# Splitting a matmul's 544 token columns 256 + 288 and shifting the weight slots in memory

## The chip, the core and the metric

The kernel runs on one core of a Trainium2 chip. The metric is device time in microseconds (us), the median of several runs. One core has a matrix engine (TensorE: PE in the profile, with its weight loads shown apart as PEld), a vector engine (DVE), a scalar engine (ACT), GpSimd (POOL) and a queue engine that issues the loads from memory (SP). On-chip memory (SBUF) holds operands; products land in PSUM, eight banks of 512 fp32 values in each of 128 partitions.

## What is computed

One inference step of a two-layer decoder trunk, for 512 prompt tokens and 32 sample tokens at once (544 tokens), with fp32 weights. Each layer has a feed-forward block, a mixer (a convolution module in layer 0, gated linear attention, GLA, in layer 1) and a second feed-forward block:

```
def swiglu_ffn(h, w_gate, w_up, w_down):
    return (jax.nn.silu(h @ w_gate) * (h @ w_up)) @ w_down
...
for i in range(DEPTH):
    x = x + 0.5 * swiglu_ffn(rms_norm(x, norm_ffn_pre[i]), ffn_w_gate[i, 0], ffn_w_up[i, 0], ffn_w_down[i, 0])
    h = rms_norm(x, norm_mix[i])
    y, s = conv_module(h, ...) if i % N_MIXERS == 0 else gla_mixer(h, ...)
    x = x + y
    x = x + 0.5 * swiglu_ffn(rms_norm(x, norm_ffn_post[i]), ffn_w_gate[i, 1], ffn_w_up[i, 1], ffn_w_down[i, 1])
return rms_norm(x, norm_final), jnp.stack(new_conv), jnp.stack(new_gla)
```

D_MODEL is 1024 and D_FF 2816. The large products are `h @ w` with 544 rows of `h`.

## The kernel before

Activations lie transposed: 128 features in the partitions, T = 544 tokens along a row. Each operand of a large product is split into a high part and a rest (`xg_hi`, `xg_lo` for normed inputs, `h_hi`, `h_lo` for hidden values, `w_hi`, `w_lo` for weights), and a product is the sum of three: high by high, high weights by low tokens, low weights by high tokens.

The work on the matrix engine comes in two kinds. **Plain units** (lines 676 and 687) produce one block of 128 output features for all 544 tokens: they serve the first feed-forward block of layer 0, the convolution's and GLA's projections and the last feed-forward block. **Fast stages** (lines 824 and 888) do the two feed-forward blocks between the mixers in another way, with weight places of their own (`W_PLACES`). The last block of the last product (line 1953) has its own loop.

A plain unit takes its weights from a ring of four slots (`RING = 4`): SP loads 8 blocks of 128 by 128 weights into `w_raw[r]` (line 582), ACT rounds them into `w_hi[r]` (line 651), DVE forms `w_lo[r]` in the place of `w_raw[r]` (line 661). `slot_products` then runs, for each of the 8 blocks k, the three products, and for each product two matmuls, since 544 columns don't fit in one PSUM bank: columns 0 to 271 into bank 2·pair, columns 272 to 543 into bank 2·pair + 1. Every matmul loads its 128 by 128 weights anew. So a block has six matmuls and a unit 48. `wide_products` does the same for two units at once. Four pairs of banks turn; DVE takes each finished pair out with one instruction of 128x544 that reads `bank_pair(pair)`, two runs of 272 with a gap between them, and then counts `evac`, for which the matrix engine waits before it writes that pair again.

The order of all this is fixed by the program text. What sets the addresses: `xg_hi`, `xg_lo`, `h_hi`, `h_lo` and the ring all start at 128 bytes past a multiple of 512. One slot's two parts are 5,120 bytes each, a multiple of 512. From one block to the next the weights move 640 bytes (`SLOT_W` = 160, of which 128 are used) and the tokens 2,176, both 128 past a multiple of 512. So the distance from a matmul's tokens to its weights, taken modulo 512 bytes, is the same for every k: 0 for the first half of the columns, and 64 the other way for the second half, which starts 1,088 bytes later. In the fast stages the weights move 512 bytes from block to block; the tokens move 2,176 bytes in line 888 and 1,088 in line 824. There the distance changes with k.

Of the kernel before, what the change touches and what calls it, by code (L numbers as in the profile page):

```python
# [34 lines left out]
P = 128  # L35
RING = 4
# [6 lines left out]
def build(nc, x_prompt, x_sample, state_conv, state_gla, norm_ffn_pre, norm_mix, norm_ffn_post, norm_final,  # L43
# [26 lines left out]
    with ctx:  # L70
# [23 lines left out]
        h_lo = sb("h_lo", [P, F, T], F32R)  # L94
        assert XG % 512 == HHI % 512 == HLO % 512
        taken[0] += (128 - taken[0]) % 512
        W_PLACE = (0, 0, 0, 0)
        RING_START = taken[0]
        SLOT_BYTES = SLOT_K * SLOT_W * 4
        w_hi, w_lo, w_raw = [], [], []  # L100
        for r in range(RING):
            start = taken[0] + 2 * r * SLOT_BYTES + W_PLACE[r]
            assert SLOT_BYTES % 512 == 0 and W_PLACE[r] + (SLOT_K - 1) * SLOT_W * 4 + P * 4 <= SLOT_BYTES
            w_hi.append(at(f"w_hi{r}", [P, SLOT_K, SLOT_W], F32R, start))
            w_lo.append(at(f"w_lo{r}", [P, SLOT_K, SLOT_W], F32R, start + SLOT_BYTES))
            w_raw.append(at(f"w_raw{r}", [P, SLOT_K, SLOT_W], F32, start + SLOT_BYTES))
        taken[0] += 2 * RING * SLOT_BYTES
        ta = sb("ta", [P, 2, T])
        TB = taken[0]
        tb = sb("tb", [P, 2, T])  # L110
# [140 lines left out]
        fac = at("fac", [P, H, TT, 3 * G + 1], F32, FAC)  # L251
        st = at("st", [P, H, NB, DV], F32, XG)

        ps = nc.alloc_psum_tensor("ps", [P, 8, 512], F32)
# [410 lines left out]
        def slot_products(pe, n, pair, a_hi, a_lo, nk=SLOT_K, k0=0, kt=SLOT_K, i=0, per=0, ready=None, halfway=None):  # L665

            pe.wait_ge(w_split, n + 1 + per * i)
            r = n % RING
            for k in range(nk):
                if ready is not None:  # L670
                    pe.wait_ge(ready[0], ready[1] + k + 1)
                if halfway is not None and k == nk // 2:
                    halfway()
                for w, a in ((w_hi, a_hi), (w_hi, a_lo), (w_lo, a_hi)):
                    for c in range(2):
                        last = nc.tensor.matmul(  # L676
                            ps[:, 2 * pair + c, 0:HALF], w[r][:, k, 0:P], a[:, k0 + k, c * HALF:(c + 1) * HALF],
                            start=(k0 + k == 0 and w is w_hi and a is a_hi),
                            stop=(k0 + k == kt - 1 and w is w_lo))
            last.then_inc(w_done, 1)  # L680

        def wide_products(pe, n, pairs, a_hi, a_lo, ready, high_ready=None, between=None):

            def products(k, j, parts):
                for w, a in parts:
                    for c in range(2):
                        last = nc.tensor.matmul(  # L687
                            ps[:, 2 * pairs[j] + c, 0:HALF], w[(n + j) % RING][:, k, 0:P], a[:, k, c * HALF:(c + 1) * HALF],
                            start=(k == 0 and w is w_hi and a is a_hi), stop=(k == SLOT_K - 1 and a is a_lo))
# [662 lines left out]
        def dve_ffn(dve, s):  # L1352
# [12 lines left out]
            def up_step(i, p, first=False):  # L1365
                n = s0 + 2 * p
                pair = (u0 + 2 * p) % 4
                dve.wait_ge(w_done, n + 1 + 4 * i)
                nc.vector.tensor_tensor(halves(ta[:, p, :]), bank_pair(pair), halves(rB[:, :]),  # L1369
                                        ALU.mult).then_inc(evac, 1)  # L1370
                if not first:
                    low(dve, n + AHEAD, i, 4)
                dve.wait_ge(w_done, n + 2 + 4 * i)
                nc.vector.tensor_tensor(halves(tb[:, p, :]), bank_pair((pair + 1) % 4), halves(rB[:, :]),  # L1374
                                        ALU.mult).then_inc(evac, 1)
                low(dve, n + 1 + AHEAD, i, 4)
                dve.wait_ge(a_done, s.a0 + p + 1 + 2 * i)
# [25 lines left out]
            def body(i):  # L1403
                for j in range(4):
                    m = j + 4 * i
                    for c in range(3):
                        low(dve, s0 + 12 * i + 3 * j + c + AHEAD)
                    dve.wait_ge(w_done, s0 + 3 * j + 3 + 12 * i)
                    nc.vector.scalar_tensor_tensor(
                        out=halves(x[:, m, :]), in0=bank_pair((u0 + j) % 4), scalar=0.5,  # L1410
                        in1=halves(x[:, m, :]), op0=ALU.mult, op1=ALU.add).then_inc(evac, 1)
                    dve_x_split(dve, s.q + 1, m)

            if s is f11:
                dve.wait_ge(f_gain, 16)

                for m in range(M - 1):
                    for c in range(3):
                        if c == 2:
                            dve.wait_ge(w_done, s0 + 3 * m + 3)  # L1420
                            nc.vector.scalar_tensor_tensor(
                                out=halves(x[:, m, :]), in0=bank_pair((u0 + m % 2) % 4), scalar=0.5,
                                in1=halves(x[:, m, :]), op0=ALU.mult, op1=ALU.add).then_inc(evac, 1)
# [810 lines left out]
        def _(dve):  # L2234
# [62 lines left out]
            for m in range(M):  # L2297
                p = m % 2
                n = pw1.s0 + 2 * m
                dve.wait_ge(w_done, n + 1)  # L2300
                nc.vector.tensor_tensor(halves(tb[:, p, :]), bank_pair(0), halves(rB[:, :]), ALU.mult).then_inc(evac, 1)  # L2301
                dve.wait_ge(w_done, n + 2)
                nc.vector.tensor_tensor(halves(ta[:, p, :]), bank_pair(1), halves(rB[:, :]), ALU.mult).then_inc(evac, 1)
# [36 lines left out]
            for u, m in enumerate(PAIRED):  # L2340
# [9 lines left out]
                elif u == 6:  # L2350
# [1 line left out]
                    dve_pair_low(dve, 0, "C")  # L2352
                dve.wait_ge(w_done, pw2.s0 + u + 1)
                nc.vector.scalar_tensor_tensor(
                    out=halves(x[:, m, :]), in0=bank_pair((pw2.u0 + u) % 4), scalar=par[:, C_BPW2 + m:C_BPW2 + m + 1],
                    in1=halves(x[:, m, :]), op0=ALU.add, op1=ALU.add).then_inc(evac, 1)
# [7 lines left out]

            dve_rsqrt(dve, 5, AUX1, (s_stat, 5))
            dve.wait_ge(w_done, gz.s0 + 1)
            nc.vector.tensor_tensor(halves(zr[:, :]), bank_pair(gpair(gz.u0)), halves(rB[:, :]),
                                    ALU.mult).then_inc(evac, 1)
            low(dve, gz.s0 + AHEAD)
            for j in range(M):  # L2370
                dve.wait_ge(w_done, gv.s0 + j + 1)
                wait(dve, g_tr, j - 1)
                nc.vector.tensor_tensor(halves(ta[:, j % 2, :]), bank_pair(gpair(gv.u0 + j)), halves(rB[:, :]),
                                        ALU.mult).then_inc(evac, 1)
                low(dve, gv.s0 + j + AHEAD)

            def r_unit(j):
                dve.wait_ge(w_done, gr.s0 + j + 1)
                if j >= 2:
                    dve.wait_ge(a_done, gla_a0 + j - 1)  # L2380
                dve.wait_ge(g_tr, M)
                nc.vector.tensor_tensor(halves(ta[:, j % 2, :]), bank_pair(gpair(gr.u0 + j)), halves(rB[:, :]),
                                        ALU.mult).then_inc(evac, 1)
                low(dve, gr.s0 + j + AHEAD)

# [107 lines left out]
            for h in range(H + 1):  # L2493
                if h < H:

                    wait(dve, g_kq, KQ * h)
                    for a, n, c in ((0, SEQ // CH, CH), (SEQ, NB, DEC)):
# [5 lines left out]
                    nc.vector.tensor_tensor(halves(ta[:, 0, :]), bank_pair(kq_pair(2 * h)), halves(rB[:, :]),  # L2503
                                            ALU.mult).then_inc(evac, 1)
                if h:
                    dve.wait_ge(g_ssc, h)
# [3 lines left out]
                if h < H:  # L2510
                    key_steps(h)
                    low(dve, gkq.s0 + 2 * h + AHEAD)
                    dve.wait_ge(w_done, gkq.s0 + 2 * h + 2)
                    nc.vector.tensor_tensor(halves(ta[:, 1, :]), bank_pair(kq_pair(2 * h + 1)), halves(rB[:, :]),
                                            ALU.mult).then_inc(evac, 1)
                if h:
                    core_steps(h - 1, 2)
# [54 lines left out]
            for j in range(M):  # L2572
                if j == M - 1:
                    for m in range(M - 1):
                        dve_x_split(dve, 5, m)
                dve.wait_ge(w_done, gwo.s0 + j + 1)
                nc.vector.tensor_tensor(halves(x[:, j, :]), bank_pair(gwo_pair(j)), halves(x[:, j, :]),  # L2577
                                        ALU.add).then_inc(evac, 1)
                if 2 <= j < 6:
                    sample_states(2 * (j - 2))  # L2580
# [62 lines left out]
```

## Time and profile before

| what | us |
|---|---|
| median of 3 runs | 2067.56 |
| lowest and highest run | 2062.78, 2070.99 |
| the profiled execution | 2061.55 |
| its span, first to last instruction | 2059.8 |
| PE busy in the span | 2016.5 |
| PE's longest single wait | 5.4 |

The profiled execution is 6.0 us under the median. Its span is 1.75 us shorter than its own time. A busy PE in this profile is not PE at its peak: matmuls overlap and their ends are modelled. The time that a matmul really costs in a dense stretch is the distance from its start to the next one's, which is the length of the stretch divided by the number of matmuls in it. The chain that ended last gives both.

### The profile page before, as it was taken

The numbers are of one execution on the slowest core, as the hardware profiler recorded it, in microseconds if no ns is written. First come the engines' busy times: TensorE is split into PE (matmuls) and PEld (weight loads), VectorE is DVE, ScalarE is ACT, GpSimd is POOL, SyncE is SP. The second block draws the span as 40 slices with busy tenths as digits, with TensorE's granted clock in tenths as the row PEclk, the third lists the DMA queues.
The fourth block names the chain that finished last, engine by engine and source line by source line (L and its number), as shares of the span: only waits on it lengthen the run. The fifth ranks groups of instructions, "written<-read, shape, count | busy, mean of one in ns | idle before, by whom it ended". The sixth has DMA issues, their size and how long they took to land.

```text
span 2059.8 us, 37486 instructions
## 1 busy us (share of the span) xinstructions
PE 2016.5 (98%) x15845; PEld 1957.1 (95%) x15845; DVE 1238.5 (60%) x1725; ACT 784.2 (38%) x1219; POOL 96.2 (5%) x116
## 2 busy tenths in 40 slices
PE   8999999999898999999999999999999999999997
PEld 8999999997588999999999999999987999999997
DVE  4575432378678974896898479663556754444322
ACT  5323222232265551554555245332434343222222
POOL 3000001100000000000000000040000300000000
PEclk9999999999999999999999999999999999999999
DMA  5323323255321332333234233232323523323322
GB/s 150 92 85 88 92 86 86 85 151 130 90 77 55 100 112 84 93 100 107 72 93 118 78 93 98 85 96 83 87 57 121 154 84 90 91 82 92 95 85 80
DMA packets 352732, 195.48 MB, mean 95 GB/s; under 512 B 9596, under 2 KB 346718, under 8 KB 352588
## 3 DMA queue, kind: packets, MB, share of 16 engines
q1 hardware_dynamic: 346348, 185.10, 31.2%
q10 hardware_dynamic: 4560, 4.82, 0.8%
q0 software_dynamic: 1696, 3.73, 0.6%
q8 instruction: 96, 1.57, 0.3%
q14 instruction: 32, 0.26, 0.0%
HBM read 177.29 MB, written 8.05 MB: 90 GB/s over the span
## 4 chain that ended last, share of the span: by engine, by line
PE 92%; DVE 4%; ACT 2%; DMA 1%; issue 1%; SPq 0%; DVEq 0%
PE ps L676 50%; PE ps L824 22%; PE ps L888 13%; PE ps L687 2%; PE ps L1672 1%; PE ps L1953 1%; PE ps L1681 1%; DVE w_lo L661 1%; DVE cv L2284 0%; DMA pin<-in_gla_onorm_g 0%; DVE odd_sum L2284 0%; DMA st<-in_state_gla 0%; PE ps L1796 0%; PE ps L1804 0%; PE ps L1929 0%
## 5 line engine op out<-in xcount | busy, mean ns | idle before, releaser
L676 PE MATMUL ps<-xg_hi,w_hi 128*128 128x272 f32 x2000 | 416.1, 289 | 1.1 <-DVE tb L2301 0.7
L676 PE MATMUL ps<-xg_lo,w_hi 128*128 128x272 f32 x2000 | 411.5, 287 | 0.0
L676 PE MATMUL ps<-xg_hi,w_lo 128*128 128x272 f32 x2000 | 411.4, 287 | 0.0
L661 DVE TENSOR_TENSOR w_lo<-w_raw,w_hi 128x1024 fp32r<-128x1024 f32 (+1 forms) x193 | 240.1, 1244 | 153.4 <-ACT w_hi L651 153.3
L651 ACT ACTIVATE w_hi<-w_raw 128x1024 fp32r<-128x1024 f32 (+1 forms) x193 | 200.6, 1040 | 345.6 <-DMA w_raw<-in_ffn_w_down 166.2
L676 PEld LDWEIGHTS ps<-xg_hi,w_hi 128*128 128x128 f32 x2000 | 312.5, 188 | 4.1 <-issue 1.6
L676 PEld LDWEIGHTS ps<-xg_lo,w_hi 128*128 128x128 f32 x2000 | 313.7, 188 | 0.0
L676 PEld LDWEIGHTS ps<-xg_hi,w_lo 128*128 128x128 f32 x2000 | 312.4, 189 | 0.0
L676 PE MATMUL ps<-h_hi,w_hi 128*128 128x272 f32 x852 | 176.5, 288 | 0.6 <-DVE x L2577 0.6
L676 PE MATMUL ps<-h_lo,w_hi 128*128 128x272 f32 x852 | 175.4, 287 | 0.0
L676 PE MATMUL ps<-h_hi,w_lo 128*128 128x272 f32 x852 | 175.2, 287 | 0.0
L676 PEld LDWEIGHTS ps<-h_lo,w_hi 128*128 128x128 f32 x852 | 133.6, 188 | 0.0
L676 PEld LDWEIGHTS ps<-h_hi,w_hi 128*128 128x128 f32 x852 | 132.8, 188 | 0.9 <-DVE x L2577 0.8
L676 PEld LDWEIGHTS ps<-h_hi,w_lo 128*128 128x128 f32 x852 | 133.2, 189 | 0.0
L1374 DVE TENSOR_TENSOR tb<-ps,rB 128x544 f32<-128x544 f32 x44 | 31.8, 724 | 151.8 <-PE ps L676 151.8
L1290 ACT ACTIVATE h_hi<-tb 128x544 f32 (+1 forms) x44 | 29.0, 659 | 154.5 <-DVE tb L1379 154.5
L948 ACT ACTIVATE tb<-ps 128x272 f32<-128x272 f32 x88 | 34.8, 395 | 130.9 <-PE ps L824 130.7
L1175 DVE TENSOR_TENSOR ns<-ps,rB 128x544 f32<-128x544 f32 x32 | 23.1, 722 | 88.2 <-PE ps L888 88.2
L1369 DVE TENSOR_TENSOR ta<-ps,rB 128x544 f32<-128x544 f32 x44 | 31.8, 723 | 58.6 <-PE ps L676 58.3
L1287 ACT ACTIVATE ta<-ta 128x544 f32<-128x544 f32 x44 | 29.1, 661 | 94.3 <-DVE ta L1369 94.3
L824 PE MATMUL ps<-xc_hi,w1a_hi 128*128 128x272 f32 x176 | 52.2, 297 | 6.4 <-issue 3.2
L824 PE MATMUL ps<-xc_hi,w1c_hi 128*128 128x272 f32 x176 | 51.7, 294 | 4.5 <-issue 4.5
(465 smaller groups left out, 4525.0 us busy)
## 6 DMA issues: line engine op xcount, KB each, us to landing
w_raw<-in_ffn_w_gate SPq DMA_DIRECT2D x44, 512.0 KB, 3.7
w_raw<-in_ffn_w_up SPq DMA_DIRECT2D x44, 512.0 KB, 3.7
w_raw<-in_ffn_w_down SPq DMA_DIRECT2D x32, 512.0 KB, 4.0
w_raw<-in_gla_w_in SPq DMA_DIRECT2D x25, 512.0 KB, 3.7
w_raw<-in_conv_w_pw SPq DMA_DIRECT2D x24, 512.0 KB, 4.1
w1a_raw<-in_ffn_w_gate SPq DMA_DIRECT2D x22, 512.0 KB, 3.9
w0a_raw<-in_ffn_w_gate SPq DMA_DIRECT2D x22, 512.0 KB, 3.8
u_shift<-uext SPq DMA_DIRECT2D x112, 66.0 KB, 2.0
```

The lines of the kernel that those rows point to most:

```text
L651: nc.scalar.activation(w_hi[n % RING][:, 0:nk, 0:P], w_raw[n % RING][:, 0:nk, 0:P], ACT.Copy).then_inc(w_high, 1)
L661: nc.vector.tensor_tensor(w_lo[n % RING][:, 0:nk, 0:P], w_raw[n % RING][:, 0:nk, 0:P], w_hi[n % RING][:, 0:nk, 0:P].bitcast(F32), ALU.subt ...
L676: last = nc.tensor.matmul(ps[:, 2 * pair + c, 0:HALF], w[r][:, k, 0:P], a[:, k0 + k, c * HALF:(c + 1) * HALF], start=(k0 + k == 0 and w is ...
L687: last = nc.tensor.matmul(ps[:, 2 * pairs[j] + c, 0:HALF], w[(n + j) % RING][:, k, 0:P], a[:, k, c * HALF:(c + 1) * HALF], start=(k == 0 a ...
L824: last = nc.tensor.matmul(ps[:, bank, 0:HALF], w[:, kw, :], a, start=(k == 0 and t == 0 and number in (1, 5, 2, 4)), stop=(k == KH - 1 and ...
L888: last = nc.tensor.matmul(ps[:, 2 * pair + t, 0:HALF], w[:, k, :], a[b][:, t * HALF:(t + 1) * HALF], start=(b == 0 and w is place.hi and a ...
L948: nc.scalar.activation(dst[:, g % 2, half * HALF:(half + 1) * HALF], ps[:, bank, 0:HALF], ACT.Copy).then_inc(p_snap, 1)
L1175: nc.vector.tensor_tensor(halves(ns[:, :]), bank_pair((u + 2 - 2 * c) % 4), halves(rB[:, :]), ALU.mult).then_inc(d_scaled, 1)
L1287: nc.scalar.activation(ta[:, p, :], ta[:, p, :], ACT.Silu).then_inc(a_done, 1)
L1290: nc.scalar.activation(h_hi[:, 2 * i + p, :], tb[:, p, :], ACT.Copy).then_inc(h_high, 1)
L1369: nc.vector.tensor_tensor(halves(ta[:, p, :]), bank_pair(pair), halves(rB[:, :]), ALU.mult).then_inc(evac, 1)
L1374: nc.vector.tensor_tensor(halves(tb[:, p, :]), bank_pair((pair + 1) % 4), halves(rB[:, :]), ALU.mult).then_inc(evac, 1)
```

## The change

Plain units split their tokens into columns 0 to 255 and 256 to 543. The first part is written to the last 256 values of the first bank, the second to the first 288 of the next bank, so that all 544 results are one run in PSUM, and DVE reads them as one run (`unit_out`) where it read two (`bank_pair`). The four ring slots start 96, 160, 224 and 288 bytes later than before; what lies behind the ring (`ta`, `tb`, `rB`, `acc`, `ident`, `ones`, `par` and smaller ones) moves by 288 bytes. The number of instructions and their order on each engine stay as they are; the fast stages, the statistics and the last block (line 1953) keep their 272 and 272 columns.

```diff
-        W_PLACE = (0, 0, 0, 0)
+        W_PLACE = (96, 160, 224, 288)
...
             start = taken[0] + 2 * r * SLOT_BYTES + W_PLACE[r]
...
-        taken[0] += 2 * RING * SLOT_BYTES
+        taken[0] += 2 * RING * SLOT_BYTES + W_PLACE[-1]
...
+        BANK, SPLIT = 512, 256
...
+        def unit_parts(pair):
+            return ((0, SPLIT, ps[:, 2 * pair, BANK - SPLIT:BANK]), (SPLIT, T, ps[:, 2 * pair + 1, 0:T - SPLIT]))
+        def unit_out(pair):
+            return ps[:, 2 * pair:2 * pair + 2, :].rearrange("p c n -> p (c n)")[:, BANK - SPLIT:BANK - SPLIT + T]
...
                 for w, a in ((w_hi, a_hi), (w_hi, a_lo), (w_lo, a_hi)):
-                    for c in range(2):
+                    for t0, t1, out in unit_parts(pair):
                         last = nc.tensor.matmul(
-                            ps[:, 2 * pair + c, 0:HALF], w[r][:, k, 0:P], a[:, k0 + k, c * HALF:(c + 1) * HALF],
+                            out, w[r][:, k, 0:P], a[:, k0 + k, t0:t1],
...
-                nc.vector.tensor_tensor(halves(ta[:, p, :]), bank_pair(pair), halves(rB[:, :]),
+                nc.vector.tensor_tensor(ta[:, p, :], unit_out(pair), rB[:, :],
                                         ALU.mult).then_inc(evac, 1)
```

`wide_products` gets the same edit as `slot_products`, and the other DVE instructions that read a plain unit's result get the same edit as the one shown. With the new places the second part starts 1,024 bytes after the first, a multiple of 512, and so the distance from tokens to weights modulo 512 is the same for every matmul of a unit: 96, 160, 224 or 288 by slot.

## Rows read from the trace of the kernel before

**Rows 1.** The page: busy time and share of the span; TensorE's granted clock by slice.
```profile
PE 2016.5 (98%) x15845; PEld 1957.1 (95%) x15845; DVE 1238.5 (60%) x1725; ACT 784.2 (38%) x1219; POOL 96.2 (5%) x116
...
PEclk9999999999999999999999999999999999999999
```

**Rows 2.** What PE waited for: us in total, times, longest us.
```profile
PE ps L824 <- issue: 7.7, 3, 3.2
PE ps L1681 <- DVE cv L2294: 5.4, 1, 5.4
...
PE ps L1953 <- DVE w_lo L661: 1.8, 1, 1.8
...
PE ps L676 <- DVE tb L2301: 0.7, 1, 0.7
PE ps L676 <- DVE x L2577: 0.6, 1, 0.6
...
PE ps L676 <- DVE ta L2514: 0.4, 1, 0.4
```

**Rows 3.** Chain that ended last, in order of time: start us, us, what.
```profile
50.75 370.36 PE ps L676 x2976
...
475.34 11.94 PE ps L676 x96
...
492.82 12.09 PE ps L676 x96
...
758.17 66.29 PE ps L888 x528
824.45 116.53 PE ps L824 x924
...
1661.76 273.28 PE ps L676 x2196
```

**Rows 4.** Groups by line and shape: xcount | busy us, mean ns | idle before.
```profile
L676 PE MATMUL ps<-xg_hi,w_hi 128*128 128x272 f32 x2000 | 416.1, 289 | 1.1 <-DVE tb L2301 0.7 <-DVE ta L2514 0.4
...
L676 PE MATMUL ps<-h_hi,w_hi 128*128 128x272 f32 x852 | 176.5, 288 | 0.6 <-DVE x L2577 0.6
...
L687 PE MATMUL ps<-xg_hi,w_hi 128*128 128x272 f32 x64 | 13.5, 292 | 0.0
```

**Rows 5.** Timeline of PE around 256-column products of GLA: start us, us, instruction.
```profile
1614.29 0.62 PE L1899 MATMUL ps<-v_s,kem 128*128 128x256 f32 x4
1614.76 0.41 PE L676 MATMUL ps<-h_hi,w_hi 128*128 128x272 f32 x2
...
1617.78 0.64 PE L1899 MATMUL ps<-v_s,kem 128*128 128x256 f32 x4
1618.27 0.41 PE L676 MATMUL ps<-h_hi,w_hi 128*128 128x272 f32 x2
...
1621.29 0.62 PE L1899 MATMUL ps<-v_s,kem 128*128 128x256 f32 x4
1621.75 0.41 PE L676 MATMUL ps<-h_hi,w_hi 128*128 128x272 f32 x2
```

**Rows 6.** Line 676, 50.5 to 421 us: duration ns min/median/max, first and last start.
```profile
L676 PEld LDWEIGHTS ps<-xg_lo,w_hi x640: 188/188/192, 50.7 to 420.4; 128*128 128x128 f32 x160
```

**Rows 7.** Groups by line of DVE, and a load's size and us to landing.
```profile
L1374 DVE TENSOR_TENSOR tb<-ps,rB 128x544 f32<-128x544 f32 x44 | 31.8, 724 | 151.8 <-PE ps L676 151.8
...
L1379 DVE TENSOR_TENSOR tb<-ta,tb 128x544 f32<-128x544 f32 x44 | 31.6, 718 | 0.0
```
```profile
w_raw<-in_ffn_w_gate SPq DMA_DIRECT2D x44, 512.0 KB, 3.7
```

More of the change, by code:

```diff
@@ L102, in build @@
             start = taken[0] + 2 * r * SLOT_BYTES + W_PLACE[r]
-            assert SLOT_BYTES % 512 == 0 and W_PLACE[r] + (SLOT_K - 1) * SLOT_W * 4 + P * 4 <= SLOT_BYTES
+            assert SLOT_BYTES % 512 == 0 and W_PLACE[r] <= W_PLACE[-1]
             w_hi.append(at(f"w_hi{r}", [P, SLOT_K, SLOT_W], F32R, start))
@@ L252, in build @@
         st = at("st", [P, H, NB, DV], F32, XG)
-        ps = nc.alloc_psum_tensor("ps", [P, 8, 512], F32)
+        BANK, SPLIT = 512, 256
+        ps = nc.alloc_psum_tensor("ps", [P, 8, BANK], F32)
         def bank_pair(pair):
             return ps[:, 2 * pair:2 * pair + 2, 0:HALF]
+        def unit_parts(pair):
+            return ((0, SPLIT, ps[:, 2 * pair, BANK - SPLIT:BANK]), (SPLIT, T, ps[:, 2 * pair + 1, 0:T - SPLIT]))
+        def unit_out(pair):
+            return ps[:, 2 * pair:2 * pair + 2, :].rearrange("p c n -> p (c n)")[:, BANK - SPLIT:BANK - SPLIT + T]
         def halves(ap):
@@ L685, in products @@
                 for w, a in parts:
-                    for c in range(2):
+                    for t0, t1, out in unit_parts(pairs[j]):
                         last = nc.tensor.matmul(
-                            ps[:, 2 * pairs[j] + c, 0:HALF], w[(n + j) % RING][:, k, 0:P], a[:, k, c * HALF:(c + 1) * HALF],
+                            out, w[(n + j) % RING][:, k, 0:P], a[:, k, t0:t1],
                             start=(k == 0 and w is w_hi and a is a_hi), stop=(k == SLOT_K - 1 and a is a_lo))
@@ L1373, in up_step @@
                 dve.wait_ge(w_done, n + 2 + 4 * i)
-                nc.vector.tensor_tensor(halves(tb[:, p, :]), bank_pair((pair + 1) % 4), halves(rB[:, :]),
+                nc.vector.tensor_tensor(tb[:, p, :], unit_out((pair + 1) % 4), rB[:, :],
                                         ALU.mult).then_inc(evac, 1)
@@ L1409, in body @@
                     nc.vector.scalar_tensor_tensor(
-                        out=halves(x[:, m, :]), in0=bank_pair((u0 + j) % 4), scalar=0.5,
-                        in1=halves(x[:, m, :]), op0=ALU.mult, op1=ALU.add).then_inc(evac, 1)
+                        out=x[:, m, :], in0=unit_out((u0 + j) % 4), scalar=0.5,
+                        in1=x[:, m, :], op0=ALU.mult, op1=ALU.add).then_inc(evac, 1)
                     dve_x_split(dve, s.q + 1, m)
@@ L1421, in dve_ffn @@
                             nc.vector.scalar_tensor_tensor(
-                                out=halves(x[:, m, :]), in0=bank_pair((u0 + m % 2) % 4), scalar=0.5,
-                                in1=halves(x[:, m, :]), op0=ALU.mult, op1=ALU.add).then_inc(evac, 1)
+                                out=x[:, m, :], in0=unit_out((u0 + m % 2) % 4), scalar=0.5,
+                                in1=x[:, m, :], op0=ALU.mult, op1=ALU.add).then_inc(evac, 1)
                         low(dve, s0 + 3 * m + c + AHEAD)
@@ L2300, in _ @@
                 dve.wait_ge(w_done, n + 1)
-                nc.vector.tensor_tensor(halves(tb[:, p, :]), bank_pair(0), halves(rB[:, :]), ALU.mult).then_inc(evac, 1)
+                nc.vector.tensor_tensor(tb[:, p, :], unit_out(0), rB[:, :], ALU.mult).then_inc(evac, 1)
                 dve.wait_ge(w_done, n + 2)
-                nc.vector.tensor_tensor(halves(ta[:, p, :]), bank_pair(1), halves(rB[:, :]), ALU.mult).then_inc(evac, 1)
+                nc.vector.tensor_tensor(ta[:, p, :], unit_out(1), rB[:, :], ALU.mult).then_inc(evac, 1)
                 dve.wait_ge(a_done, conv_a0 + m + 1)
@@ L2354, in _ @@
                 nc.vector.scalar_tensor_tensor(
-                    out=halves(x[:, m, :]), in0=bank_pair((pw2.u0 + u) % 4), scalar=par[:, C_BPW2 + m:C_BPW2 + m + 1],
-                    in1=halves(x[:, m, :]), op0=ALU.add, op1=ALU.add).then_inc(evac, 1)
+                    out=x[:, m, :], in0=unit_out((pw2.u0 + u) % 4), scalar=par[:, C_BPW2 + m:C_BPW2 + m + 1],
+                    in1=x[:, m, :], op0=ALU.add, op1=ALU.add).then_inc(evac, 1)
                 dve_combo_sums(dve, f01.q, m % KH, m // KH)
@@ L2366, in _ @@
             dve.wait_ge(w_done, gz.s0 + 1)
-            nc.vector.tensor_tensor(halves(zr[:, :]), bank_pair(gpair(gz.u0)), halves(rB[:, :]),
+            nc.vector.tensor_tensor(zr[:, :], unit_out(gpair(gz.u0)), rB[:, :],
                                     ALU.mult).then_inc(evac, 1)
@@ L2372, in _ @@
                 wait(dve, g_tr, j - 1)
-                nc.vector.tensor_tensor(halves(ta[:, j % 2, :]), bank_pair(gpair(gv.u0 + j)), halves(rB[:, :]),
+                nc.vector.tensor_tensor(ta[:, j % 2, :], unit_out(gpair(gv.u0 + j)), rB[:, :],
                                         ALU.mult).then_inc(evac, 1)
@@ L2381, in r_unit @@
                 dve.wait_ge(g_tr, M)
-                nc.vector.tensor_tensor(halves(ta[:, j % 2, :]), bank_pair(gpair(gr.u0 + j)), halves(rB[:, :]),
+                nc.vector.tensor_tensor(ta[:, j % 2, :], unit_out(gpair(gr.u0 + j)), rB[:, :],
                                         ALU.mult).then_inc(evac, 1)
@@ L2502, in _ @@
                     dve.wait_ge(w_done, gkq.s0 + 2 * h + 1)
-                    nc.vector.tensor_tensor(halves(ta[:, 0, :]), bank_pair(kq_pair(2 * h)), halves(rB[:, :]),
+                    nc.vector.tensor_tensor(ta[:, 0, :], unit_out(kq_pair(2 * h)), rB[:, :],
                                             ALU.mult).then_inc(evac, 1)
@@ L2513, in _ @@
                     dve.wait_ge(w_done, gkq.s0 + 2 * h + 2)
-                    nc.vector.tensor_tensor(halves(ta[:, 1, :]), bank_pair(kq_pair(2 * h + 1)), halves(rB[:, :]),
+                    nc.vector.tensor_tensor(ta[:, 1, :], unit_out(kq_pair(2 * h + 1)), rB[:, :],
                                             ALU.mult).then_inc(evac, 1)
@@ L2576, in _ @@
                 dve.wait_ge(w_done, gwo.s0 + j + 1)
-                nc.vector.tensor_tensor(halves(x[:, j, :]), bank_pair(gwo_pair(j)), halves(x[:, j, :]),
+                nc.vector.tensor_tensor(x[:, j, :], unit_out(gwo_pair(j)), x[:, j, :],
                                         ALU.add).then_inc(evac, 1)
```

## The prediction

> **What bounds the kernel now.** I read the page first: PE is busy in 98% of the span, and its clock is granted in full (2.4 GHz) throughout [rows 1]. Then PE's waits: the longest is 5.4 us, and plain units (line 676) wait 0.7, 0.6 and 0.4 us in all [rows 2]. So no other engine and no load holds plain units up; their time is the number of matmuls by the time from one start to the next. I call that time the pace, and read it from the chain that ended last, since a matmul's own duration there (289 ns mean [rows 4]) overlaps its neighbours. The long loop of the first feed-forward block has 2976 matmuls in 370.36 us, 124.45 ns each; the last one's has 2196 in 273.28 us, 124.44 [rows 3]. Of plain matmuls there are three groups of 2000 (one row of three stands), three of 852 and six of 64 [rows 4]: 6000 + 2556 + 384 = 8940. At 124.45 ns they take 1112.6 us, 54% of the span. A change of 1 ns in their pace is 8.94 us, 0.43% of the time.
>
> What a pace is made of: 272 columns at 2.4 GHz, one column in a cycle, would be 113.3 ns. That one column costs one cycle is borne out by GLA's 256-column products, which have operands of the same kind: four of them take 0.47, 0.49 and 0.46 us until the next plain matmul starts [rows 5], 118.3 ns each on the mean. Sixteen columns less save 124.45 - 118.3 = 6.1 ns, 0.38 ns a column; a cycle is 0.417. So some 11 ns of each matmul are not columns. They differ between stages though form, columns and clock are the same: 124.45 in line 676, 66.29 / 528 = 125.55 in line 888, 116.53 / 924 = 126.11 in line 824 [rows 3]. What does differ is where the operands lie.
>
> **The change part by part.**
>
> The split. Two matmuls of 272 become one of 256 and one of 288. With 0.38 ns a column the first saves 6.1 ns and the second costs 6.1: a pair stays at 248.9 ns, so I take 0. Bounds: the three stretches of four have 115 to 122.5 ns [rows 5]. If the 256 part runs at either end and the 288 part at 130.6, a pair changes by -3.3 or +4.2 ns; with 4470 pairs that is -15 to +19 us.
>
> The places. All operands before start at multiples of 64 bytes. In line 676 the distance from tokens to weights, modulo 512, changes at every matmul between two values but is the same in all blocks of a unit. In line 888 it changes at every matmul and from block to block as well, in line 824 from block to block by 64. The pace is lowest where the distances are fewest. After the change a unit has one distance for all of its 48 matmuls, or 36 in a last slot of six blocks. No row shows one distance, nor a start at 32 past a multiple of 64, which the weights now have. I bound it. Above: the step from line 676 up to the dearer neighbours, 1.1 ns to line 888 and 1.7 to line 824, 1.7 × 8940 = +15 us. Below: all of the 11 ns, -98 us; but as a 256 part has been seen no faster than 115 ns [rows 5], and a 288 part can't go below its columns (120.0 ns), a pair can hardly go under 235 ns, which is 4470 × 13.9 = -62 us. I take the step that the stages already show, once more in the same direction: between 1.1 and 1.7 the mean is 1.4, and I put it at 1.5 ns a matmul, since this time the last change of distance goes: 8940 × 1.5 = -13.4 us. That is a reading of a trend of three stages, not a measured price, and I say below how it may fail. One row warns: the convolution's projections take 11.94 us for 96 matmuls in one place and 12.09 in the next [rows 3], 124.4 and 125.9 ns, with the same distances. So distance isn't everything, and 1.5 ns is also what a pace moves for reasons that I can't name.
>
> At this place a rule speaks against the change. What the rows show is a pace that differs by 1.7 ns with nothing but addresses differing [rows 3]. The Trainium skill (SBUF — State Buffer, Who interferes with whom) gives PE two read ports of its own, one for moving operands and one for weight loads, and says that "PE and ACT never wait on anyone"; by that rule places would be worth 0, and the sum would be 0 too. The trace doesn't bear it out fully, but it doesn't show the price of the new places either; this rule is the second case below.
>
> DVE's reads as one run. An evacuation takes 724 ns with the gap, and the same form from SBUF, without a gap in any operand, 718 [rows 7]. At best 6 ns each, and DVE waits 151.8 us for line 676 in that group alone, so it is hidden: 0. If cover went, PE would show waits on `evac`; there are four pairs of banks, a unit takes 6.0 us (48 × 124.45 ns), so a pair has three units' time.
>
> Loads and other tiles. A slot's load lands in 3.7 us [rows 7] and is issued three units (17.9 us) ahead; even at twice that it, ACT's rounding and DVE's low part stay inside. Tiles behind the ring move by 288 bytes; they are read by DVE and ACT, whose rows are not on the path in plain units: 0. The change adds no wait, no instruction and moves none past another.
>
> The sum, against the profiled execution: 2061.55 + 0 - 13.4 = 2048.1. The median of the runs is 6.0 us above that execution, so 2067.56 - 13.4 = 2054.2; I say 2054. Of this case alone the range is 2040 to 2057.
>
> **The rivals.**
>
> No change, 2067 (2058 to 2077): the places aren't what sets the 11 ns, and the split is linear in columns. For it speaks that the paces of 124.4 and 125.9 come with the same distances [rows 3]; against it that the three stages keep their own paces over hundreds of matmuls. The rule of the Trainium skill (SBUF — State Buffer, Who interferes with whom) gives this case as well.
>
> Much faster, about 2023: weights that start half-way between multiples of 64 meet the tokens' reads far less often, and about half of the 11 ns goes: 8940 × 5 = -44.7 us. For it: all places so far share the same remainder modulo 64, and all pay 11 to 13 ns more than their columns, so the common remainder may be what costs. Against it: nothing shows the other remainder.
>
> Slower, about 2087: the 256 part ends on its weight load. A weight load takes 188 ns in nearly every record [rows 6], about as long whatever the matmul, and starts with the matmul before it, so it must hide behind that matmul. With 272 columns before it, it has 124 ns, with 256 it has 118. [...] The point from which it decides is a load that needs more than the 118 ns; at 122.5, the slowest four of rows 5, each pair costs 4.2 ns more: 4470 × 4.2 = +19 us. For it: one 256-column stretch has had that pace. Against it: the mean of the three is 118, and loads vary by no more than 4 ns [rows 6]. The 288 part can't give it back, as its own columns bind.
>
> That the change does nothing of what it says I leave out: the columns and the addresses follow directly from the text.
>
> **How the numbers follow.** Forecast 0.40, much faster 0.10, no change 0.27, slower 0.23. Faster and slower count from 0.5% (10 us), about what a measurement of this kernel can tell from no change: faster 0.50, same 0.27, slower 0.23. The range has to leave out no more than 2 in 10: from 2021, which takes in most of the much faster case, to 2084, which takes in no change and the larger half of the slower case. With cases of both signs, the forecast's own range is 2040 to 2057.
>
> **What would show it.** The chain's row of 2976 matmuls, 370.36 us now, should read 365.9 (122.95 ns), and 370 if places don't matter, some 355 in the much faster case and 376 in the slower. The rows of lines 888 and 824 should stay at 66.29 and 116.53: they are the control. In the timeline a 256 part should take about 117 ns to the next start and a 288 part about 129; if the split rather than the places is at work, the two will not differ by 12 to 13 ns. DVE's evacuations should stay within 1% of 724 ns, and PE's waits in plain units under 1 us each; a wait of line 676 on DVE or a load would prove my cover wrong. The forecast is wrong if pace goes up, or if it goes down by more than 3 ns.

## The result, and the profile after

The changed kernel takes 2073.49 us (2070.49 to 2075.04) beside 2066.18 us (2062.78 to 2070.99) for the kernel before: 1.0038 times as long, with an interval of 1.0025 to 1.0051. That is 0.4% slower, 7.9 us by the ratio. The prediction said 13.4 us faster. The time lies inside the whole range of the prediction, but outside the forecast's own 2040 to 2057, and on the other side of no change.

The profiled execution took 2072.6 us, its span 2070.9; before it was 2061.55 and 2059.8. All lines of the code are 9 higher: plain units are line 685 (and 696), the fast stages lines 833 and 897, DVE's evacuations lines 1378 and 1383.

The first view is again the page, with busy time by engine and the granted clock; it answers to [rows 1].

```profile
PE 2028.6 (98%) x15845; PEld 1968.3 (95%) x15845; DVE 1239.1 (60%) x1725; ACT 784.3 (38%) x1219; POOL 96.3 (5%) x116
...
PEclk9999999999999999999999999999999999999999
```

PE has the same 15845 matmuls and is busy for 12.1 us more. A 9 in the row of the clock means 90% or more of a slice of some 51 us, so a short stretch at the lower level can hide in it, and below one does. In both long loops the granted clock is 1.00 (2.4 GHz), before and after: there the same work takes longer at the same clock. The second view, what PE waited for (us in all, times, longest), says that nothing came in between; it answers to [rows 2].

```profile
PE ps L833 <- issue: 8.0, 3, 3.6
PE ps L1690 <- DVE cv L2303: 5.4, 1, 5.4
...
PE ps L685 <- DVE tb L2310: 0.7, 1, 0.7
...
PE ps L685 <- DVE x L2586: 0.6, 1, 0.6
...
PE ps L685 <- DVE ta L2523: 0.4, 1, 0.4
PE ps L685 <- issue: 0.3, 1, 0.3
```

Plain units wait for DVE in the same three places, for the same 0.7, 0.6 and 0.4 us. The costliest groups and the DMA list show the same of DVE and the loads; they answer to [rows 7].

```profile
L1383 DVE TENSOR_TENSOR tb<-ps,rB 128x544 f32<-128x544 f32 x44 | 31.9, 724 | 152.7 <-PE ps L685 152.6
...
w_raw<-in_ffn_w_gate SPq DMA_DIRECT2D x44, 512.0 KB, 3.8
```

An evacuation that reads one run of 544 values takes 724 ns, as it did with two runs of 272, and a load lands in 3.8 us instead of 3.7. What is left is the pace, the time from one start to the next, and the chain that ended last shows it (start us, us, what; it answers to [rows 3]).

```profile
3.80 7.65 DMA pin<-in_gla_onorm_g
...
51.84 373.30 PE ps L685 x2976
...
479.34 12.12 PE ps L685 x96
...
497.00 12.05 PE ps L685 x96
...
762.97 66.23 PE ps L897 x528
829.20 116.53 PE ps L833 x924
945.73 66.29 PE ps L897 x528
...
1319.55 66.29 PE ps L897 x528
...
1669.79 275.18 PE ps L685 x2196
1945.52 16.70 PE ps L685 x132
```

The long loop takes 373.30 us for 2976 matmuls, 125.44 ns each, where it took 124.45; the last one 275.18 us for 2196, 125.31 ns. The fast stages, which the change doesn't touch, stay at 116.53 and 66.29 us (one of the four at 66.23). They are the control: the slower pace of plain units is not something that all matmuls share.

Where the 11.1 us of the two profiled executions arose can be read from when the same piece of the chain begins in each:

| piece | begins before, us | begins after, us | gained on the way there, us |
|---|---|---|---|
| long loop, x2976 | 50.75 | 51.84 | 1.09 |
| line 824 / 833, x924 (first) | 824.45 | 829.20 | 3.66, of which 2.94 in the long loop |
| line 888 / 897, x528 (last) | 1312.27 | 1319.55 | 2.53, all at one restart of line 833 after a wait, at a lower clock (below) |
| last loop, x2196 | 1661.76 | 1669.79 | 0.75 |
| groups of 132 | 1935.59 | 1945.52 | 1.90 in the last loop |
| end of the span | 2059.8 | 2070.9 | 1.17, most of it in five groups of 132 |

Of the first 1.09 us, 0.74 are those of a small load that took 7.65 us and not 6.91. The 2.53 us are a matter of the clock, as the chain shows, first before and then after the change:

```profile
1011.44 3.13 issue
1014.57 3.63 PE ps L824 x27
```

```profile
1016.18 3.12 issue
1019.31 6.18 PE ps L833 x27
```

In both executions PE stood still for some 3.1 us and then ran the same 27 matmuls. Before, the granted clock over them was 1.00; after, it was 0.54, that is 1.2 GHz for nearly all of the stretch. The change touches none of these matmuls, and the lower clock doesn't go with the pace of plain units: with the split alone and with the places alone (both below) the same piece takes 3.63 us, with steps of 128 bytes 6.14. So nothing ties these 2.53 us to the change. Without them and the first 1.09 the two profiles differ by 7.5 us.

In the two long loops plain units are 0.94 ns a matmul dearer. If all 8940 are, that is 8.4 us, near the 7.9 us of the timed runs (5.2 to 10.5 by the interval).

Which part of a pair it is, a short stretch of the timeline of PE shows (start us, us, instruction; a row of x2 is a pair).

```profile
99.80 0.30 PE L685 MATMUL ps<-xg_lo,w_hi 128*128 128x288 f32 x1
99.93 0.41 PE L685 MATMUL ps<-xg_hi,w_lo 128*128 128x256 f32 x2
100.18 0.41 PE L685 MATMUL ps<-xg_hi,w_hi 128*128 128x256 f32 x2
...
102.68 0.41 PE L685 MATMUL ps<-xg_lo,w_hi 128*128 128x256 f32 x2
```

From 99.93 to 102.68 us there are 11 pairs: 250 ns a pair, where 248.9 would be a pair of before. The single 288 part at 99.80 has 0.13 us to the next start. The rounding hides more than that, so from here on paces of a part or of a ring slot are means over all starts of single matmuls in the long loop, put to their slots by the order of the program. For the four slots (96, 160, 224 and 288 bytes later) they are 125.0, 125.2, 125.5 and 125.7 ns. A 256 part has 116.7, 115.4, 119.2 and 117.9 ns, 117.3 on the mean; a 288 part 133.4, 135.0, 131.8 and 133.6, 133.4 on the mean. Before, each slot had 124.45: 125.06 for its first part, 123.84 for its second.

### The profile page after: what moved, and what is told of

The parts are those of the page before. It is cut to its first block, busy times and chain, and to the rows that moved or that the text cites. A ratio compares the mean times of both kernels' runs of the same rounds, so it can differ in the third digit from the quotient of the medians.

```text
span 2070.9 us, 37486 instructions
## 1 busy us (share of the span) xinstructions
PE 2028.6 (98%) x15845; PEld 1968.3 (95%) x15845; DVE 1239.1 (60%) x1725; ACT 784.3 (38%) x1219; POOL 96.3 (5%) x116
## 4 chain that ended last, share of the span: by engine, by line
PE 92%; DVE 4%; ACT 2%; DMA 1%; issue 1%; SPq 0%; DVEq 0%
PE ps L685 50%; PE ps L833 22%; PE ps L897 13%; PE ps L696 2%; PE ps L1681 1%; PE ps L1962 1%; PE ps L1690 1%; DVE w_lo L670 1%; DVE cv L2293 0%; DMA pin<-in_gla_onorm_g 0%; DVE odd_sum L2293 0%; DMA st<-in_state_gla 0%; PE ps L1805 0%; PE ps L1813 0%; PE ps L1938 0%
## 5 line engine op out<-in xcount | busy, mean ns | idle before, releaser
L685 PE MATMUL ps<-xg_hi,w_hi 128*128 128x256 f32 x2000 | 418.9, 291 | 1.4 <-DVE tb L2310 0.7
L685 PE MATMUL ps<-xg_hi,w_lo 128*128 128x256 f32 x2000 | 412.0, 287 | 0.0
L685 PE MATMUL ps<-xg_lo,w_hi 128*128 128x256 f32 x2000 | 411.8, 287 | 0.0
L685 PEld LDWEIGHTS ps<-xg_hi,w_hi 128*128 128x128 f32 x2000 | 321.0, 188 | 4.7 <-issue 2.1
L685 PEld LDWEIGHTS ps<-xg_lo,w_hi 128*128 128x128 f32 x2000 | 322.3, 189 | 0.0
L685 PEld LDWEIGHTS ps<-xg_hi,w_lo 128*128 128x128 f32 x2000 | 320.3, 188 | 0.0
L685 PE MATMUL ps<-h_hi,w_hi 128*128 128x256 f32 x852 | 177.5, 290 | 0.6 <-DVE x L2586 0.6
L685 PE MATMUL ps<-h_lo,w_hi 128*128 128x256 f32 x852 | 175.7, 287 | 0.0
L685 PE MATMUL ps<-h_hi,w_lo 128*128 128x256 f32 x852 | 175.5, 287 | 0.0
```

Of the source, the lines that this page charges most:

```text
L685: last = nc.tensor.matmul(out, w[r][:, k, 0:P], a[:, k0 + k, t0:t1], start=(k0 + k == 0 and w is w_hi and a is a_hi), stop=(k0 + k == kt - ...
```

## The experiments

All paces are from the chain that ended last, long loop and last loop, unless a slot is named.

**The two halves of the change apart.** The first kernel has the split alone; with `W_PLACE` 0 it already has one distance for every matmul.

```diff
-        W_PLACE = (96, 160, 224, 288)
+        W_PLACE = (0, 0, 0, 0)
```

> The split of 256 and 288 columns with the four slots where they lay before, so that tokens and weights of every matmul start at the same place modulo 512 bytes (distance 0). If the new places of the slots are what costs, the pace of the long plain loop comes back to 124.45 ns or below (370.4 us for 2976 matmuls) and the time to that of the kernel before. If the split itself costs, because a part of 256 columns and one of 288 are dearer than two of 272, the pace stays at about 125.4 ns (373.3 us) or above and the time at +0.4%.

The second has the places alone: parts of 272 columns, two distances a unit as before, and the result still as one run in PSUM.

```diff
-        BANK, SPLIT = 512, 256
+        BANK, SPLIT = 512, 272
```

> Two parts of 272 columns, with the slots 96, 160, 224 and 288 bytes later and the results as one run in PSUM. If the places cost, the pace stays near 125.4 ns in spite of the even split (373 us for 2976 matmuls); if the split costs, it is 124.45 ns or less (370.4 us). If weights that start at 32 past a multiple of 64 cost in themselves, both parts of all four slots are dearer than the 125.1 and 123.8 ns that the parts of 272 columns had before.

The rows of the chain, the split alone:

```profile
52.34 372.00 PE ps L685 x2976
...
1664.35 274.51 PE ps L685 x2196
```

and the places alone:

```profile
51.07 373.15 PE ps L685 x2976
...
1667.92 275.34 PE ps L685 x2196
```

The split alone measured 1.0014 (1.0004 to 1.0024), 125.0 ns in every slot: a pair costs 250.0 ns and not 248.9, which for 4470 pairs is 4.9 us. The places alone measured 1.0034 (1.0020 to 1.0048), 125.4 ns, by slot 125.7, 125.1, 125.9 and 124.9: 8940 × 0.93 = 8.3 us. Each half is dearer by itself, and both together (125.4) are hardly dearer than the places alone. The two don't add up, so a pace is not a sum of a price for the split and a price for places. Each kernel here has one profiled execution, and its paces are those of that execution; the two loops of a kernel agree within 0.13 ns in all but two kernels, which come last.

**Is it the remainder of 32, or moving anything at all?** Two kernels step the slots by 32 bytes, once with the split and once without; one steps them by 128.

```diff
-        W_PLACE = (96, 160, 224, 288)
+        W_PLACE = (0, 32, 64, 96)
```

> The split of 256 and 288 columns with the four slots 0, 32, 64 and 96 bytes later, so that each slot shows one distance from tokens to weights. The pace by slot is to be read. If starts at 32 past a multiple of 64 cost, slots 1 and 3 are dearer (125.5 ns or more) than slots 0 and 2 (124.5 or less). If what counts is the distance modulo 128, slot 2 (64) is the cheapest, as a distance of 64 was in line 824. If the split alone costs, all four slots lie at 125.0 to 125.7 ns.

The same places with the even split (`SPLIT` 272):

> Two parts of 272 columns with the four slots 0, 32, 64 and 96 bytes later. Slot 0 repeats the kernel before and should read 124.45 ns. If starts at 32 past a multiple of 64 cost, slots 1 and 3 are dearer by about 1 ns; if they don't, all four lie within 0.3 ns of each other.

```diff
-        W_PLACE = (96, 160, 224, 288)
+        W_PLACE = (0, 128, 256, 384)
-        BANK, SPLIT = 512, 256
+        BANK, SPLIT = 512, 272
```

> Two parts of 272 columns, the four slots 0, 128, 256 and 384 bytes later, the results as one run in PSUM. If the pace depends on the distance from tokens to weights modulo 128 bytes alone, all four slots read the 124.45 ns of the kernel before, and the time is its time: then neither the layout in PSUM nor the tiles moved behind the ring cost anything. If what counts reaches further than 128 bytes, slots 1 to 3 differ from slot 0 by 0.5 ns or more.

With the split the four slots have 125.1, 125.8, 125.0 and 125.3 ns, without it 124.6, 125.2, 125.1 and 126.0. A start at 32 past a multiple of 64 (second and fourth slot) is no faster anywhere; the common remainder before was not what cost. The steps of 128 bytes are the clearest picture. The timeline of PE, at the first row of each of four units in a row:

```profile
93.72 0.41 PE L685 MATMUL ps<-xg_hi,w_hi 128*128 128x272 f32 x2
...
99.70 0.41 PE L685 MATMUL ps<-xg_hi,w_hi 128*128 128x272 f32 x2
...
105.74 0.41 PE L685 MATMUL ps<-xg_hi,w_hi 128*128 128x272 f32 x2
...
111.72 0.41 PE L685 MATMUL ps<-xg_hi,w_hi 128*128 128x272 f32 x2
```

The units of slots 0, 1 and 2 take 5.98, 6.04 and 5.98 us for the same 48 matmuls: 124.6, 125.8 and 124.6 ns. Over the whole loop the slots have 124.44, 125.98, 124.44 and 125.97 ns. So places alone, in multiples of 64 bytes, change the pace by 1.5 ns, and places that differ by 256 bytes have the same one. Here the tiles behind the ring moved by 384 bytes and the results lie as one run in PSUM, and slots 0 and 2 still have the pace of before: neither costs anything in the pace. The whole kernel measured 1.0029 (1.0020 to 1.0039).

This also decides the reason for no change. By the Trainium skill (SBUF — State Buffer, Who interferes with whom) PE waits for no other engine at SBUF, and one rival of the prediction took from it that places are worth 0. The trace disagrees with that reading: 124.44 against 125.98 ns between slots of one kernel, with the same instructions.

**How the pace goes with the split.** Three kernels divide the tokens in other ways, all with `W_PLACE` 0.

```diff
-        BANK, SPLIT = 512, 256
+        BANK, SPLIT = 512, 264
```

> Parts of 264 and 280 columns, slots where they lay before, so the distances of the two parts are 0 and 32 bytes. If an uneven split costs by itself (columns beyond 272 are dearer than those below are cheap), the mean pace lies half-way between 124.45 (272 and 272) and 125.0 ns (256 and 288), at about 124.7. If distances are what counts, it is near what a distance of 32 gave with even parts, 125.2 ns, or above.

With `SPLIT` 240 in the same line:

> Parts of 240 and 304 columns, slots where they lay before; the second part starts 960 bytes after the first, so the distances are 0 and 64 as with even parts. If an uneven split costs by itself, the mean pace is 125.5 ns or more, since the parts are twice as far apart as 256 and 288. If a short part ends on its weight load, the part of 240 stays at 115 ns or more where its columns would make it about 111. If distances alone count, the mean pace is back at 124.5 ns.

With `SPLIT` 288, so that the long part comes first:

> The longer part first: 288 and 256 columns, slots where they lay before; the second part starts 1152 bytes after the first, a distance of 0 modulo 128 for both, as with 256 and 288. If only lengths and distances modulo 128 count, the pace is that of 256 and 288 with the same slots, 125.0 ns. If it matters which part's weight load runs behind which part, it differs by 0.5 ns or more.

The chain of the kernel with 240 and 304 columns:

```profile
51.09 375.31 PE ps L685 x2976
```

and its weight loads in the long loop (duration ns, least, median and greatest, then first and last start):

```profile
L685 PEld LDWEIGHTS ps<-xg_hi,w_hi x625: 187/188/189, 51.7 to 420.9; 128*128 128x128 f32 x157
```

| parts | short part, ns | long part, ns | pair, ns |
|---|---|---|---|
| 272 and 272 (before) | 123.8 | 125.1 | 248.9 |
| 264 and 280 | 121.1 | 128.9 | 250.0 |
| 256 and 288 | 117.6 | 132.4 | 250.0 |
| 288 and 256 | 118.6 | 131.4 | 250.0 |
| 240 and 304 | 110.3 | 141.9 | 252.2 |

Here the slower rival falls as a mechanism: a part of 240 columns runs at 110.3 ns, so a weight load of 188 ns doesn't hold a part at 118 or 122. Nor are loads longer at the changed kernel's places, 32 past a multiple of 64, where the median stays at 188 ns:

```profile
L685 PEld LDWEIGHTS ps<-xg_hi,w_hi x630: 187/188/193, 51.8 to 420.5; 128*128 128x128 f32 x158
```

In these kernels the cost is in the long part. Over its columns (0.417 ns each) a 240 part has 10.3 ns more, 256 10.9, 264 11.1, 280 12.2, 288 12.4 and 304 15.3. With the 272 of before at 11.1, what comes on top of the columns grows faster on the long side than it shrinks on the short one, and every uneven split costs more than the even one at these places. But it is no price by width: 264, 256 and 288 columns first all give 250.0 ns a pair, and 125.0 is neither of the two paces that were expected of 264 and 280. Nor does it hold at all places: in the steps of 32 bytes the slot at 64 has 125.0 ns with the uneven split and 125.1 with the even one, the slot at 96 has 125.3 and 126.0. As every split also moves the start of the second part, width and distance aren't told apart here.

One pair of kernels does tell them apart. Its chain, with 288 columns first:

```profile
50.89 372.00 PE ps L685 x2976
```

Counted as in the prediction, parts of 288 and 256 columns have two distances in turn (0 and 128), and parts of 256 and 288 have one (0). Both take 372.00 us, 125.0 ns. With the same two widths, one distance for every matmul was worth nothing here.

**Is it the number of changes of distance?** The prediction's step was that a pace falls when the distance from tokens to weights changes more seldom. Two kernels keep everything of before and only write the six matmuls of a block in another order. With the parts outside, the distance changes twice a block and not six times:

```diff
-                for w, a in ((w_hi, a_hi), (w_hi, a_lo), (w_lo, a_hi)):
-                    for c in range(2):
+                for c in range(2):
+                    for w, a in ((w_hi, a_hi), (w_hi, a_lo), (w_lo, a_hi)):
```

> The kernel before with the loops of a block turned round: all three products of the first 272 columns, then all three of the second. The distance from tokens to weights now changes twice in a block where it changed six times; lengths, places and layout are those of before. If fewer changes of distance make a lower pace, as the prediction took it, it falls below 124.45 ns (370.4 us for 2976 matmuls), by 0.5 ns or more. If that was a wrong reading, it stays at 124.45 or goes up, by steps of about 3.3 ns for a block of six as in the runs so far (125.0, 125.6, 126.1 ns).

With the order of the parts turned round for the middle term, it changes four times:

```diff
-                for w, a in ((w_hi, a_hi), (w_hi, a_lo), (w_lo, a_hi)):
-                    for c in range(2):
+                for w, a, parts in ((w_hi, a_hi, (0, 1)), (w_hi, a_lo, (1, 0)), (w_lo, a_hi, (0, 1))):
+                    for c in parts:
```

> The kernel before with the parts of the middle product turned round (first, second; second, first; first, second): the distance changes four times in a block, at places where the tokens stay in the same columns. If the number of changes counts, the pace lies between that of the kernel before (124.45 ns, six changes) and that with two changes; otherwise on one of the steps 124.45, 125.0, 125.6 or 126.1 ns without order.

The chain with the parts outside:

```profile
51.42 376.95 PE ps L676 x2976
...
1672.46 278.15 PE ps L676 x2196
```

and with the order turned round:

```profile
50.83 372.01 PE ps L676 x2976
...
1667.23 274.51 PE ps L676 x2196
```

Six changes a block have 124.45 ns, four 125.0, two 126.67, and none (the split alone) 125.0. There is no trend, and the step from six to two goes the wrong way: the kernel with two measured 1.0071 (1.0052 to 1.0089), the dearest of all. The order also sets which bank a matmul writes: with the parts outside, three in a row go to the same one, where the banks took turns before. So the 126.67 can't be put down to distances alone, and no kernel gives even parts one distance. But what the step promised, a lower pace with fewer changes, shows nowhere: not in these two kernels, not between 288/256 and 256/288 columns, not in the split alone.

**Can places be chosen for a better pace?** If a pair of distances had a pace of its own, the best places could be looked up. One kernel has two places in turn, with the even split:

```diff
-        W_PLACE = (96, 160, 224, 288)
+        W_PLACE = (192, 64, 192, 64)
-        BANK, SPLIT = 512, 256
+        BANK, SPLIT = 512, 272
```

> Two parts of 272 columns, slots 192, 64, 192 and 64 bytes later, results as one run in PSUM. The set of distances of slots 1 and 3 is that of the kernel before with the parts swapped (64 and 0). If the pace depends on the set of distances modulo 256 alone, slots 1 and 3 read 124.45 ns; if on which part has which, about 125.1 as slot 2 of the earlier scan. Slots 0 and 2 (192 and 128) should be the dearest, near the 126.0 ns of a distance of 128.

Its chain:

```profile
51.78 371.18 PE ps L685 x2976
...
1667.92 273.88 PE ps L685 x2196
```

The slots at 64 have 125.5 ns, those at 192 123.98, the lowest pace so far. I had taken those for the dear ones, so that was a miss, but it gave the attempt at a kernel faster than both: all four slots at 192, in the kernel before.

```diff
-        W_PLACE = (0, 0, 0, 0)
+        W_PLACE = (192, 192, 192, 192)
```

> The kernel before with all four slots 192 bytes later and nothing else changed: parts of 272 columns, distances 192 and 128 in every unit. If the pace follows from the pair of distances alone, every slot reads the 123.98 ns of slots 0 and 2 of the run with 192 and 64, the long loop takes 369.0 us for 370.4, and the time falls by 0.47 ns times 8940, 4.2 us or 0.2%. If that low pace came from the units with 64 that stood between, the slots are back at 124.45 ns or above and the time doesn't move.

With it ran the split with all slots at 192:

```diff
-        W_PLACE = (96, 160, 224, 288)
+        W_PLACE = (192, 192, 192, 192)
```

> The split of 256 and 288 columns with all four slots 192 bytes later: one distance, 192, for every matmul. With a distance of 0 the split read 125.0 ns against 124.45 of even parts. If the split costs of itself, it reads 0.5 ns above the 123.98 of even parts at 192, about 124.5; if what it cost was only the other pair of distances, it can fall to 123.9 or below, since 192 is the cheapest distance that a part of 272 columns showed (122.6 ns).

and the kernel before with the whole region of the ring moved by 192, its fast stages too:

```diff
-        taken[0] += (128 - taken[0]) % 512
+        taken[0] += (320 - taken[0]) % 512
```

> The kernel before with the whole ring region 192 bytes later, so that the fast stages' weights that lie in it move too. The plain loop should read 123.98 ns as with the slots alone. Line 888 with weights in the moved region then has pairs of distances 192, 128 and 64, 0 by turns where it had 0, 192 and 128, 64; by the paces of plain units (123.98 and 125.46 against 124.44 and 125.98) its 125.55 ns should fall by about 0.5 ns to 125.0, and stay 125.55 where the weights lie outside. Line 824 goes through all four distances either way and should stay near 126.1 ns. If the pair of distances is no cause of its own, lines 888 and 824 do not follow this.

The chain with all slots at 192:

```profile
51.81 375.31 PE ps L676 x2976
...
1464.27 47.79 PE ps L676 x384
...
1671.95 272.07 PE ps L676 x2196
1944.56 16.64 PE ps L676 x132
```

The same for the ring moved as a whole:

```profile
50.94 375.31 PE ps L676 x2976
...
765.09 66.16 PE ps L888 x528
831.24 116.51 PE ps L824 x924
...
1671.76 272.07 PE ps L676 x2196
```

In the long loop the same code with the weights at the same places holds 126.11 ns, over all 2976 matmuls; in the last loop it holds 123.89, over all 2196. The row of 384 runs to the end of its last matmul; from start to start it has 123.9 too. The groups of 132 right behind the last loop are back at 126.1. In the kernel with places in turn the same distances had 123.98. So a pair of distances doesn't have one pace. The two kernels agree to the hundredth of a us in both loops, so it isn't the scatter of single matmuls: the pace that a stretch falls into stays with it. Moving the fast stages as well brought their line 888 to 66.12 to 66.16 us (125.2 to 125.3 ns), no more. Neither kernel gained: 1.0024 (1.0011 to 1.0036) and 1.0034 (1.0022 to 1.0047). The split with all slots at 192 has 372.01 us, 125.0 ns, as at 0.

Of the timed executions of the kernel with all slots at 192, seven lie between 2070.2 and 2073.8 us and three between 2062.4 and 2065.1, with much the same granted clock (0.992 to 0.994 and 0.993 to 0.995 over the span). The long loop at the pace of the last would take 2976 × 2.22 ns = 6.6 us less, which would fit such a gap. No profile of a short one is there, so this is an argument and not shown.

## Why the prediction was wrong

**What bounds the kernel: right.** Plain units are set by their pace, and neither by a wait nor by another engine. The waits, the evacuations (724 ns) and the loads (3.8 us) stayed, and the change of pace alone (8.4 us) accounts for the measured 7.9. That the clock is full throughout was read from the page's digits; it holds for the long loops, but not for short stretches elsewhere (in the kernel before, from 636 to 644 us, it was 0.68).

**DVE's reads, loads, other tiles at 0: right.** The cover held, and the steps of 128 bytes show that the tiles that move behind the ring cost nothing.

**The split at 0, with bounds of -15 to +19 us: right within its bounds, off by one term.** The 256 part was put at 118 ns and has 117.3. The 288 part was put at 130.6, by going on with 0.38 ns a column, and has 133.4, or 132.4 in the split alone. The line was drawn from one width shorter than 272 and used beyond it on the longer side. The two parts differ by 16.1 ns and not by 12 to 13, which had been named as the sign that the split is at work. At places 0 the split alone costs 4.9 us by its pace, 2.9 us by the timed runs (1.0014).

**The places at -13.4 us: this is the step that failed.** It read three stages, at 124.45, 125.55 and 126.11 ns, as an order by the number of distances, and went one further in that direction. One distance for all was to give 122.95 ns. It gives 125.0 in the split alone and 125.0 to 125.7 by slot after the change, more than the 124.45 of two in turn, and two changes a block have 126.67. The three stages did differ, but not because of what was counted. In place of -13.4 us the paces show +4.9 for one distance in the split alone, +8.3 for the places with even parts, and +8.4 for both: the term is wrong in sign and not only in size. The warning was in the text: 96 projections in 11.94 us and then 12.09 with the same distances [rows 3]. It was taken for scatter of the price. It was a sign that the same distances can hold more than one pace, by about as much as the trend itself. Without the trend the sum of the prediction is 0, and its likeliest case would have been no change, 2067.

**The rivals.** No change (2067) has the nearest time, 2073.5 lying within its bounds of 2058 to 2077, but its reason doesn't hold: places do matter, 1.5 ns in the steps of 128 bytes. Slower (2087) has the right side, but lies 14 us above the measured time; its mechanism doesn't hold, as a 240 part runs at 110.3 ns and the 288 part is the dear one. Much faster (2023) is refuted: weights at 32 past a multiple of 64 have 124.9 to 126.0 ns wherever they were tried.

**What was said would show it.** The row of 2976 reads 373.30, between 370 (no change) and 376 (slower); a pace that goes up was named as the mark of a wrong forecast. The control rows stayed.

What makes a stretch fall into one pace rather than another was not found. The runs show that the places, the order of the parts and the split each change it, and that two stretches of the same code with the weights at the same places can differ. They don't show what in PE or in its reads does it, and whether a stretch's beginning decides it wasn't tried.

## What to carry to other kernels

Before moving operands to better addresses, read the pace from the chain for every long stretch of the same code: where two of them differ with the weights at the same places, no price of an address can be read from them. A trend of three stages is a reason for an experiment of one line (here the order within a block), not for a term of a sum. And if a matmul's time is not its columns alone, don't go on along the line to longer ones: measure the split itself, at the places that it will have, since even parts were cheaper at some places here and uneven ones at others. A difference of a few us between two profiles may also be the clock after a wait: read the granted clock of a piece before giving its time to the change.

## What the runs showed of the chip that was not expected

Where all slots have the same places, a block of six matmuls (two parts by three terms, 1632 columns or 680 ns at 2.4 GHz) doesn't take any time in the long loops but one of a few, some 3.33 ns apart, which are eight cycles of 2.4 GHz. From the rows of the chain, six times the us by the number of matmuls:

| ns for six matmuls | where |
|---|---|
| 743.3 | all slots at 192, last loop |
| 746.7 | before, both loops |
| 750.0 | split alone, at places 0 and 192; parts 264/280 and 288/256; order turned round |
| 753.3 | line 888, control in nearly all runs |
| 756.7 | line 824, control; all slots at 192, long loop; parts 240/304 |
| 760.0 | parts outside, long loop |

The steps lie in no single matmul, since its two parts differ by 1.1 to 32 ns within a block. And with slots at different places the times lie between the steps (746.7 and 755.9 by turns in the steps of 128 bytes, 750.0 to 754.5 after the change). Nor does line 888 always lie on one: it has 752.6 once after the change (66.23 us), and 751.4 to 751.8 where the ring moved as a whole. I read it as a pattern between a matmul's own reads and the weight loads beside it that settles and repeats with the block. That the long loops of these kernels lie on steps is shown; what settles is argued.
